# Reordering a state-space scan: sample steps between the first tile's steps, gate pieces among them, the second tile's scan last

## The diff under test

The scan goes through a list: groups 0 to 7 of tile 0 and the samples in turn, then the eight groups of tile 1. The gate's twelve pieces (block, tile) are no longer ahead of the convolution but stand between scan steps -1 and 12, with their tanh and their products. Tile 0's output projection, norm and queries stand between the steps of tile 1; at the scan's end ten pick steps have been done and ten are left, the last five of them issued after the scan's last step and tile 1's scaling and turning. Buffers are laid out anew: the samples' new states have an area of their own, the prompt's states lie in u, and seven of the 14 row slots cover nothing that the last scan steps use.

```diff
-        plan_project("z", I["in_blocks"], KD, D_INNER)
         for n in range(CONV_DIM // 512):
             for half in range(2):
                 plan_weight(("xbc", n, half), I["in_blocks"][D_INNER // 512 + n, half])
+        plan_project("z", I["in_blocks"], KD, D_INNER)
...
+        hT = u[:, 1:3, :].rearrange("p s (a c) -> p (s a) c", c=256)
+        h0 = [v.rearrange("p (b c) -> p b c", b=4) for v in (u[:, 0, :], gain[:, 0, :], area(15360, 1024), area(23360, 1024))]
+        EARLY_SLOTS = 7
...
+        GATE_TURNS = {-1: ((0, 0), (0, 2)), 0: ((0, 1),), 1: ((1, 0),), 2: ((1, 2),), 4: ((1, 1),), 5: ((2, 0),), 6: ((2, 2),),
+                      8: ((2, 1),), 9: ((3, 0),), 10: ((3, 2),), 12: ((3, 1),)}
+
+        SCAN = [(t, g) for g in range(GROUPS) for t in (0, 2)] + [(1, g) for g in range(GROUPS)]
...
+            def gate_tile(n, t):
+
+                acc = claim(pe, ("z", n, t))
                 for half in range(2):
                     w = weight(pe, ("z", n, half), ("z", n, 2))
+                    for k in range(4):
+                        kk = half * 4 + k
+                        for c in range(1 if t < 2 else 2):
+                            out, cols = (acc, w[:, k, :]) if t < 2 else \
+                                (acc[64 * c:64 * c + 64, 0:256], w[:, k, 256 * c:256 * c + 256])
+                            mm = pe.matmul(out, uT[:, kk, OFF[t]:OFF[t] + ROWS[t]], cols, start=(kk == 0), stop=(kk == KD - 1))
+                mm.then_inc(*full(("z", n, t)))
...
+            def after_step(n):            # TensorE
+
+                if n == 15:
+                    turn_rows(0)
+                    ring[0] = 6
+                if n in (16, 17):
+                    for part in range(4):
+                        out_part(n - 16, part)
+                if n == 17:
+                    ring[0] = NB
+                if n == 18:
+                    turn_rows(2)
+                if n == 19:
                     pe.wait_ge(*sk_in.at(0))
                     norm_transposes("ffn0", (0,))
+                if n in (21, 22):
+                    first_scores(n - 21)
+                if 19 <= n < 23:
+                    first_queries(n - 19)
...
+            gate_turn(-1)
+            for n in range(len(SCAN)):
+                if n + 1 < len(SCAN):
+                    scan_front(*SCAN[n + 1])
+                scan_back(*SCAN[n])
+                gate_turn(n)
+                after_step(n)
+            turn_rows(1)
+            first_scores(2)
             first_scores(3)
...
+                if n == 15:               # VectorE
+                    turn_rows(0)
+                if n == 17:
+                    add_to_h("out", 0, 0, 1)
+                    norm("ffn0", FFN_SLOT, (0,))
+                if n == 18:
+                    turn_rows(2)
+                if n >= 22:
+                    advance(early_picks, (2, 3)[n - 22])
+            scale_rows(1)
+            turn_rows(1)
+            advance(early_picks, 5)
...
-            pool.wait_ge(*dve_done.at(("gated", 2, GROUPS - 1)))
-            pool.wait_ge(*act_done.at(("gsq", 2, GROUPS - 1)))
...
                     if use > 0:
                         pool.wait_ge(slot_free[k].sem, use)
+                    elif k == EARLY_SLOTS:
+                        pool.wait_ge(*dve_done.at(("gated", 1, GROUPS - 1)))
+                        pool.wait_ge(*act_done.at(("gsq", 1, GROUPS - 1)))
+                        pool.wait_ge(*full_at(("state", 1, GROUPS - 1)))
```

More of the change, by code:

```diff
@@ L176, in build, with claim @@
         bank_uses, ring, turn = [0] * NB, [NB], [0]
-        def claim(pe, key):
-            b = turn[0] % ring[0]
-            turn[0] += 1
+        def claim(pe, key, at=None):
+            b = turn[0] % ring[0] if at is None else at
+            turn[0] += at is None
             bank_uses[b] += 1
@@ L289, in build @@
         bcT = area(6144, 16, NTOK)
-        xs = [area(11264, D_INNER), area(11264 + D_INNER, D_INNER), area(29440, D_INNER)]
-        btok = area(17408, 3, 1024)
-        T0 = 20480
+        xs = [area(11264, D_INNER), area(29504, D_INNER), area(11264 + D_INNER, D_INNER)]
+        btok = [area(17216, 1024), area(28480, 1024), area(18240, 1024)]
+        Z_OF = (0, 2, 1)
+        T0 = 19264
         raw = area(T0, 4, 347)
@@ L299, in build @@
         sg = area(T0 + 7984, 3, NTOK)
[L301 to L313, removed]
+        hnew = area(19264, 2, 4, 256)
+        ctm = area(21312, 2, 8, 64)
+        bm = area(22336, 2, 4, 128)
+        seg_l = area(24384, 2, 4, 128)
+        dec = area(25408, 2, 512)
+        xdt = area(26432, 2, 256)
+        xdtt = area(26944, 2, 256)
+        yt = area(27456, 2, 256)
+        dxs = area(27968, 2, 256)
+        cbm = area(16384, 2, 128)
+        hT = u[:, 1:3, :].rearrange("p s (a c) -> p (s a) c", c=256)
+        h0 = [v.rearrange("p (b c) -> p b c", b=4) for v in (u[:, 0, :], gain[:, 0, :], area(15360, 1024), area(23360, 1024))]
+        EARLY_SLOTS = 7
         da_of = bm[0:64, 0, 0:2, :].rearrange("p a c -> p (a c)")
@@ L504, in stepper @@
             return s, freeing
+        GATE_TURNS = {-1: ((0, 0), (0, 2)), 0: ((0, 1),), 1: ((1, 0),), 2: ((1, 2),), 4: ((1, 1),), 5: ((2, 0),), 6: ((2, 2),),
+                      8: ((2, 1),), 9: ((3, 0),), 10: ((3, 2),), 12: ((3, 1),)}
+        SCAN = [(t, g) for g in range(GROUPS) for t in (0, 2)] + [(1, g) for g in range(GROUPS)]
         def step_of(t, g):
-            return t * GROUPS + g
+            return SCAN.index((t, g))
         def tri_of(t):
@@ L594, in project_block, with gate_turn @@
                             mm.then_inc(*full((key, n, t)))
-            def gate_block(n):
-                acc = {t: claim(pe, ("z", n, t)) for t in ALL}
+            def gate_tile(n, t):
+                acc = claim(pe, ("z", n, t))
                 for half in range(2):
                     w = weight(pe, ("z", n, half), ("z", n, 2))
[L601 to L609, removed]
+                    for k in range(4):
[5 more added lines that the diff above has]
+                mm.then_inc(*full(("z", n, t)))
+            def gate_turn(n):
+                for piece in GATE_TURNS.get(n, ()):
+                    gate_tile(*piece)
             pe.wait_ge(*cst_in.at("cst"))
@@ L620, in _ @@
                 mm.then_inc(*full(("dt", t)))
-            gate_block(0)
-            for n in range(1, 4):
-                gate_block(n)
             def to_tokens(n):
@@ L700, in scan_back @@
                     bank = claim(pe, ("state", t, g))
-                    pe.matmul(bank[:, 0:256], btok[:, t, g * 128:(g + 1) * 128], xdtt[:, x, :], start=True, stop=True)\
+                    pe.matmul(bank[:, 0:256], btok[t][:, g * 128:(g + 1) * 128], xdtt[:, x, :], start=True, stop=True)\
                       .then_inc(*full(("state", t, g)))
@@ L707, in turn_rows @@
                 for q in range(4):
-                    transposes(("yT", t, q), [(j * 128, z[0:ROWS[t], t, (4 * q + j) * 128:(4 * q + j + 1) * 128])
+                    transposes(("yT", t, q), [(j * 128, z[0:ROWS[t], Z_OF[t], (4 * q + j) * 128:(4 * q + j + 1) * 128])
                                               for j in range(4)])
@@ L740, in first_scores, with out_part @@
                 scores(0, 0, [q])
[L742 to L757, removed]
+            def out_part(n, part):
+                if part == 0:
+                    claim(pe, ("out", n, 0), 6 + n)
+                bank = banks[:, 6 + n, :]
+                pe.wait_ge(*freed(("yT", 0, part)))
+                w = weight(pe, ("out", n, part), ("out", n, 0) if part == 3 else ("read", "out", n, part))
+                for k in range(4):
+                    kk = part * 4 + k
+                    mm = pe.matmul(bank, uT[:, kk, 0:128], w[:, k, :], start=(kk == 0), stop=(kk == 15))
+                mm.then_inc(*(full(("out", n, 0)) if part == 3 else part_read.mark(("read", "out", n, part))))
+            def after_step(n):
[10 more added lines that the diff above has]
+                if n == 19:
                     pe.wait_ge(*sk_in.at(0))
                     norm_transposes("ffn0", (0,))
[L760 to L763, removed]
+                if n in (21, 22):
+                    first_scores(n - 21)
+                if 19 <= n < 23:
+                    first_queries(n - 19)
             for q in range(6):
@@ L1133, in first_select @@
             def first_select():
-                for _ in range(8):
+                for _ in range(10):
                     yield
@@ L1216, in _ @@
             load_gain(FFN_SLOT, "ffn0", I["norm_ffn"][0:1, :])
[L1217 to L1220, removed]
             def store_state(blk):
@@ L1225, in store_state @@
                              hnew[:, blk % 2, :, :]).then_inc(*hnew_out[blk % 2].mark(blk, 16))
-            for t in range(3):
-                for half in range(2):
-                    sp.wait_ge(*full_at(("uT", "mix0", t, half)))
             def load_state(blk):
@@ L1240, in store_final @@
```

(133 more changed lines are left out.)

## The computation

```python
def mamba_mixer(u, conv_buf, h0, w_in, ...):
    zxbcdt = u @ w_in                         # z (the gate), xbc, dt
    xbc, new_buf = causal_conv(xbc, conv_buf, conv_w, conv_b)
    xbc = jax.nn.silu(xbc)                    # -> xs, bm, cm
    dt = jax.nn.softplus(dt + dt_bias)
    y, h = ssd_scan(xs, dt, a, bm, cm, h0)    # 8 groups of 4 heads, chunks of 128
    y = y + d_skip[:, None] * xs
    y = y.reshape(b_, t_, D_INNER) * jax.nn.silu(z)
    y = y normalised in 8 groups * norm_g
    return y @ w_out, new_buf, h

def peer(u, w_query, sub_keys, expert_u, expert_v):   # after the mixer
    q = u @ w_query; s = q against sub_keys; two rounds of top_k(16)
    ue, ve = expert_u[idx], expert_v[idx]     # 128 rows of 4 KB per token, each
    return sum_k softmax(best)[k] * gelu(u . ue[k]) * ve[k]
```

## The kernel as it stood

| | |
|---|---|
| median of three runs | 2392.15 us |
| the profiled execution | 2391.57 us, span 2389.8 us |
| busy TensorE / VectorE / GpSimd / ScalarE | 1700.4 / 1565.4 / 1342.8 / 279.9 us |
| DMA | 853.87 MB, mean 357 GB/s |
| software DMA queue (the gathers) | 671.17 MB |
| first gather | 472.9 us |

### Its profile

One profiled execution on the slowest core, in us unless ns is written; L12 is line 12 of the kernel. 1 busy time (PEld: TensorE's weight loads), 2 busy tenths in 40 slices (PEclk: granted clock), 3 DMA queues, 4 the chain that ended last, 5 costly groups with the idle time before them and its releaser, 6 DMA issues. The chain is left out here.

```text
span 2389.8 us, 22905 instructions
## 1 busy us (share of the span) xinstructions
PE 1700.4 (71%) x7437; PEld 748.8 (31%) x7437; DVE 1565.4 (66%) x3812; ACT 279.9 (12%) x694; POOL 1342.8 (56%) x1496
## 2 busy tenths in 40 slices
PE   7999799493546666178778586786867765656678
PEld 4577567333401100022334133361225210001112
DVE  2388776999887984952634998878966466433311
ACT  2133211001100000011201111111112000000000
POOL 0011653355667777765665456754545547777774
PEclk9999899696777666589899797897878876899999
DMA  4331247399999999999999999999999999999997
GB/s 165 119 129 71 96 166 267 140 399 405 421 419 419 419 419 420 420 400 421 420 420 420 400 401 404 420 421 410 422 416 407 411 422 393 419 420 420 420 407 305
DMA packets 217239, 853.87 MB, mean 357 GB/s; under 512 B 25248, under 2 KB 27360, under 8 KB 201120
## 3 DMA queue, kind: packets, MB, share of 16 engines
q0 software_dynamic: 184320, 671.17, 69.3%
q1 hardware_dynamic: 32800, 181.23, 19.1%
HBM read 840.03 MB, written 12.17 MB: 357 GB/s over the span
## 5 line engine op out<-in xcount | busy, mean ns | idle before, releaser
L2141 DVE SCALAR_TENSOR_TENSOR arena<-arena,banks 128x1024 f32<-128x1024 f32 x640 | 764.7, 1219 | 417.6 <-DMA arena<-peer_u,arena 410.8
L1077 PE MATMUL banks<-arena 128*32 128x512 f32 x2560 | 688.5, 705 | 375.1 <-DMA arena<-peer_v,arena 370.3
L2491 POOL DMA_INDIRECT arena<-peer_u,arena x640 | 606.8, 948 | 359.2 <-issue 156.0
L2491 POOL DMA_INDIRECT arena<-peer_v,arena x640 | 609.1, 952 | 324.5 <-issue 175.3
L1077 PEld LDWEIGHTS banks<-arena 128*32 128x32 f32 x2560 | 92.6, 116 | 852.7 <-DMA arena<-peer_v,arena 682.4
L885 PE MATMUL banks<-wring,uT 128*128 128x512 f32 (+3 forms) x448 | 206.0, 606 | 14.5 <-DMA wring<-o_blocks 6.8
L563 PE MATMUL banks<-cst,arena 128*128 128x128 f32 (+2 forms) x349 | 62.6, 335 | 175.0 <-DVE arena L2157 100.3
L639 PE MATMUL banks<-uT,wring 128*128 128x320 f32 x512 | 139.1, 433 | 0.0
L885 PEld LDWEIGHTS banks<-wring,uT 128*128 128x128 f32 (+1 forms) x448 | 74.9, 176 | 152.1 <-issue 145.0
L2423 POOL COPY arena<-arena 128x3 f32<-128x3 f32 x32 | 6.0, 188 | 205.2 <-ACT arena L1420 205.2
L563 PEld LDWEIGHTS banks<-cst,arena 128*128 128x128 f32 (+2 forms) x349 | 48.6, 173 | 221.9 <-issue 79.3
(11 more groups left out here) (272 smaller groups left out, 1899.6 us busy)
## 6 DMA issues: line engine op xcount, KB each, us to landing
wring<-query_blocks SPq DMA_DIRECT2D x40, 1024.0 KB, 8.4
wring<-in_blocks SPq DMA_DIRECT2D x24, 1024.0 KB, 6.9
wring<-q_blocks SPq DMA_DIRECT2D x18, 1024.0 KB, 11.0
wring<-out_blocks SPq DMA_DIRECT2D x16, 1024.0 KB, 7.9
wring<-ple_gate_blocks SPq DMA_DIRECT2D x12, 1024.0 KB, 8.3
arena<-peer_u,arena POOLq DMA_INDIRECT x640, 11.4
arena<-peer_v,arena POOLq DMA_INDIRECT x640, 11.1
out_sample_ssm<-arena SPq DMA_DIRECT2D x16, 512.0 KB, 4.0
```

The source lines that it names most:

```text
L1077: mm = pe.matmul(sums(t, at, half), place_of(t, at), rows_buf[:, k, half * 512:(half + 1) * 512], start=at < spots(t), stop=False, skip_gr ...
L2141: dve.scalar_tensor_tensor(rows_buf[:, k, :], rows_buf[:, k, :], 1.0, u_now, ALU.mult, ALU.mult, accum_out=pact[:, n % 2, at:at + 1]).then ...
L2491: pool.indirect_dma_start(rows_buf[:, k, :], None, tables[kind], bass.IndirectOffsetOnAxis(ap=rows, axis=0))\
```

## Forecast, written ahead of the run

TensorE and VectorE were taken to bound the kernel in turn before the expert rows, full DMA engines from 480 us. First gather 22 us sooner, less 8 us given back, made a 14 us gain: 2378 us, range 2362 to 2393.

## On the chip

About level: a run takes 0.31% more time than it did.

The changed kernel takes 2400.88 us (median of 8 runs, 2398.63 to 2407.28) against 2393.84 us before (8 runs); the ratio is 1.0031, with a 95% interval of 1.0019 to 1.0043. The profiled execution took 2398.63 us, span 2396.8 us, 7.0 us more than the span before.

A forecast was written before the change was run, and what follows sets the result against it.

The forecast's parts named there:

- The gate out of the way: Ahead of the convolution: moving the gate projection, 72.8 us of TensorE, into the scan starts and ends the convolution some 73 us sooner.
- the convolution is bound by VectorE: Ahead of the scan: the convolution was taken as VectorE-bound, ending near 190 instead of 262 us.
- The scan has 235 us of TensorE work: In the scan, after the convolution's end near 190 us: about 235 us of TensorE work, gate projection included.
- the first gather comes at 450 us: Start of the expert stream: about 450 us, 22 us sooner, with 10 us set-up and hand-over, idle gaps, 11 us first picks.
- GpSimd's waits for the samples' stores go: In the scan: the 9.4 us gather wait and most of GpSimd's 75.9 us for stores vanish, counted within the 22 us.
- What is given back: In the expert stream: leftover picks at about 2 us each, scaling and turning load VectorE; 8 us taken off the gain.
- 14 slots and 11 free microseconds after 600 us: In the expert stream: row slots hide some 17 us of leftover VectorE work; VectorE has 11 us free from 600 to 640.
- The strongest way to the other side: In the scan: gate pieces (6 us) delay waiting steps, stretching it 30 us; stream near 480 us, time 2402 us; slower given 0.12.

## Review

### Why the prediction was wrong

It forecast 14 us less; the change costs 7 us (2393.84 to 2400.88 us, ratio 1.0031). The main cause: in the new order VectorE stands idle while TensorE does tile 0's output projection and queries. From 340 to 440 us it was busy for 50.49 us instead of 70.59, with TensorE equally busy (85.64 and 85.69 us). So it takes up the expert stream behind: rows are asked for 12.3 us sooner, but the first dot product starts 4.1 us later (488.1 against 484.0 us), with ten of the first tile's 20 pick steps done instead of 12, and from 460 to 600 us the transfers run at 340 instead of 362 GB/s. The proof is the run with the first tile's query blocks moved on TensorE behind tile 1's last steps, and on VectorE all picks behind tile 1's steps, scaling and turning, with the step order and the gate pieces kept: 2389.38 us, ratio 0.9980. VectorE's waits for the fronts of tile 1's steps fell from 33.0 to 11.0 us, and it was busy for 62.33 us of that stretch; its wait for the output projection, 10.6 us, stayed.

- The gate out of the way lets the convolution and the scan begin some 73 us sooner. Right: the last matmuls of the scan's set-up moved from 254.4 to 185.4 us, 69 us. With the gate put back ahead of the convolution and the new order kept, the kernel took 2421.48 us, 19 us more, so the pieces do fill TensorE's gaps. The reason that the convolution is bound by VectorE does not fit the trace, though nothing hangs on it: from 120 to 240 us of the kernel before TensorE was busy the whole time, VectorE for about 17 of each 20 us.
- The scan has 235 us of TensorE work, and the first gather comes at 450 us. The work is right, the gather missed by 11 us, at 460.6. From 185.4 to 459.4 us, when the first expert numbers are written, TensorE was busy for 232.09 us, but idle for 42, where the sum had room for some 25, set-up and first picks included (450 less 190 and 235). It took the old scan's idle time for free room that either engine could use. The first product that closes a step moved from 262.3 to 205.3 us, 57 us, the last only from 465.6 to 447.9 us, 18 us.
- GpSimd's waits for the samples' stores go. Right (75.9 us became 27.1), and worth nothing: GpSimd then waited 29.9 us for the first quad's expert numbers. Nor could the seven row slots that come free early gain anything: the last scan product that the other slots wait for started at 447.9 us, ahead of the first gather at 460.6.
- What is given back is 8 us. This is the step that failed most. It is 19 us: the 12.3 us by which the stream starts sooner and the 7.0 us by which the span grew. So of the 21 us between forecast and result some 10 lie in the start of the stream and 11 here. The term named the right thing, picks left to a full VectorE, but it was sized wrongly. It took the pick steps done at the first gather for 12 before and five after; they were ten and five, as the last two of the 12 ran from 474.5 to 479.4 us. It priced a step at about 2 us; five steps with nothing between them took 15.6 us (469.8 to 485.4), 3.1 each. And it set off against them 14 slots and 11 free microseconds after 600 us. With the searches of two quads left out the new order gained 17 us (2383.97 us), and the old order nothing (2395.43 us, ratio 1.0012): that work was on the path in one order and off it in the other.
- The strongest way to the other side was a scan stretched by gate pieces, with the stream starting near 480 us and a time of 2402 us. The time came out near that, but by luck, on another way: the stream started sooner and the loss came behind it. One part of the mechanism is real. While tile 0 and the samples alternate, VectorE waited 50.1 us for fronts of steps on TensorE, and 3.7 us with the gate ahead; even so the pieces saved 19 us.

A second account of mine fell too, that VectorE was waiting for the first scores. With the query blocks two to a step the scores came sooner and the kernel took 2413.87 us, 12 us more: VectorE's longest wait for a step of tile 1 grew from 11.3 to 18.2 us, and all such waits from 33.0 to 39.2. That run also put five more pick steps ahead of the dot products, and how the 12 us divide is open. What VectorE lacked was the next scan step, not the scores.

The new order of the steps and of the blocks and picks among them, with the gate where it was, costs 26 us (ratio 1.0109); interleaving the gate returns 19. The old order had set the samples' steps beside TensorE's long blocks, and had ten pick steps done by the last of them. The new one sets tile 1's steps there, and puts the blocks ahead of them. How these 26 us divide between the poorer mix and the place of the blocks was not separated; moving the query blocks, and five pick steps, behind tile 1's steps gained 12 us with the gate interleaved.

### What to carry to other kernels

When work is moved, add up the busy time of every engine by stretch, not only of the one that seems to bound it: a stretch with TensorE full and VectorE half idle is a debt if VectorE is full in the next one. The Trainium skill says in "Perfetto Trace Analysis", section "Optimization Strategy", that the most-contended engine can change over time and that interleaving such regimes may pay; by that, the runs here agree, with 19 us for the gate among the scan's steps and 26 us lost where the new order took the samples' steps away from TensorE's long blocks. Where a long block and a short step feeding another engine are both ready, issue the short step first (here 12 us), and don't take an earlier first transfer for a gain while its consumer is behind: look when the consumer starts, and what it still has to do by then.

### What the runs showed of the hardware

The gate's matmuls cost nearly the same laid between scan steps as in one run ahead: 75.1 us in 256 records against 72.8.

```profile
L612 PE MATMUL banks<-wring,uT 128*128 128x512 f32 (+1 forms) x256 | 75.1, 505 | 0.0
```

A stream that starts early and then stands for want of free slots gains nothing: in the changed kernel a gather landed a median 6.3 us after its issue up to 540 us, against 11.4 before, and the bytes moved by 600 us were still 3.7 MB fewer (114.3 against 118.0 MB). That the gathers landed sooner because fewer were under way is likely, but not shown.

The same VectorE instruction can be busy three times as long: two products of 128x512 on one line of the kernel before, 2 us apart, took 0.69 and 2.27 us.

```profile
457.31 0.69 DVE L1989 TENSOR_TENSOR arena<-arena 128x512 f32<-128x512 f32 x1
459.48 2.27 DVE L1989 TENSOR_TENSOR arena<-arena 128x512 f32<-128x512 f32 x1
```

What stretched the second is not shown. So busy time is not quite the same as work done.
